# Expert tokens gathered and expert outputs added by indirect DMA in a two-layer encoder with eight experts

## The chip, the cores and the metric

The kernel runs on one core of one Trainium2 chip. The metric is the device time of that core in microseconds, the median of several runs. The core has a matrix engine (TensorE, PE in the profile), a vector engine (VectorE, DVE), a scalar engine (ScalarE, ACT), GpSimd (POOL) and a queue engine (SyncE, SP). Each works through its own list of instructions in order and meets the others at semaphores. SBUF is the memory beside the engines, PSUM the memory that PE writes, in eight banks of 128 x 512 floats, and DRAM is the large one outside. Transfers between DRAM and SBUF are done by 16 DMA engines.

## What is computed

Two encoder layers on 256 tokens of width 1024. The first (dilated attention, dense feed-forward) and the mixer of the second are left as they are. What the change touches is the last sub-layer: a router picks two of eight experts for each token, each expert is a SwiGLU network of width 3584, and the two outputs are added with their gate weights.

```python
def _swiglu(h, w_gate, w_up, w_down):
    return (jax.nn.silu(h @ w_gate) * (h @ w_up)) @ w_down

def _moe_swiglu(h, router_w, router_b, w_gate, w_up, w_down):
    ...
    logits = (t @ router_w).astype(jnp.float32) + router_b.astype(jnp.float32)
    top_logits, top_idx = lax.top_k(logits, TOP_K)
    gates = jax.nn.softmax(top_logits, axis=-1)
    combine = jnp.einsum('tk,tke->te', gates,
                         jax.nn.one_hot(top_idx, N_EXPERTS, dtype=jnp.float32)).astype(h.dtype)
    y = jnp.zeros_like(t)
    for e in range(N_EXPERTS):
        y = y + combine[:, e:e + 1] * _swiglu(t, w_gate[e], w_up[e], w_down[e])
    return y.reshape(B, S, D)
```

After it, `x = layer_norm(ALPHA * x + y)` ends the program.

## The kernel before

**Numbers in two parts.** All weights are float32. PE multiplies in a format called float32r, and every product of a weight and an activation is made of three matmuls: high part by high part, high by low, low by high (the helper `three`, L1203 to L1205). The weights come in units of 128 x 2048 floats, 1 MB each. SP loads a unit into a ring of six buffers, RAW (L368). ACT copies it to HI (L642), which rounds it. DVE subtracts HI from RAW and writes the low part, LOD or LOE (L1072). PE then uses HI and the low part. HI and the low parts are rings of six too. SP may refill a RAW buffer once DVE is through with it: it waits on lo_done. ACT may write a HI buffer once PE is through with the unit six before: it waits on used.

**One expert** is 42 units, numbered here u0 to u41, of 12 matmuls each. u0, u1 are the gate weights of the first 512 columns and u2, u3 the up weights (`expert_in`). Then come seven steps. In each of the first six PE takes two gate units of the next 512 columns, transposes the hidden block EH of the current ones (`hidden_t`, L1523), takes two up units, and takes two down units (`expert_down`). In the last step only the transposes and u40, u41 are left. The first of these steps (u4 to u9) is written out, since it carries the extra work below. The others are a loop on every engine. ACT and DVE have the matching order: ACT the sigmoid, DVE the products with it (L1112, L1117), ACT and DVE the high and low part of the transposed hidden block, EHTH (L672) and EHTL (L1121), which `expert_down` waits for.

**Which tokens.** An expert works on up to 128 slots (CAP). DVE keeps POSC, which holds for each token and expert its slot number or a number that fits none, and its gate weight. `slot_map` copies one expert's columns to CURC (L1062) and compares them with 0 to 127 (L1066). That gives CURS, a matrix of ones and zeros, tokens by slots. `gather` is 16 matmuls in plain float32 that multiply the token rows XG with CURS (L1480). It gives the expert's tokens, transposed, in banks 5 and 6, and ACT and DVE make XEH and XEL of them. It stands at the end of the expert before, between the last transposes and u40. In the written-out step, after `hidden_t`, PE transposes CURS to CURT (L1551) and multiplies CURS with the gate weights (L1553); ACT copies the results to CURT and CG, the gate weight of each slot (L692, L694).

**Bringing results back.** The output of an expert stays in banks 2 and 3 until the next expert has begun. ACT scales it by CG into YH (L657), DVE makes the low part YL (L1093), and PE's `scatter`, eight matmuls between u3 and u4, multiplies CURT with both into banks 4 to 7 (L1490, L1491). DVE adds these to X, the running sum in SBUF (L1103). The last expert's output is sent back at the end in plain float32 (L1597). If an expert has more than 128 tokens, a second pass over all experts runs. It did not run here: the trace holds 336 units, eight times 42.

The order on each engine is written out by hand; no scheduler moves anything. GpSimd has only a handful of plain loads before the experts, and none during them.

Of the kernel before, what the change touches and what calls it, by code (L numbers as in the profile page):

```python
# [5 lines left out]
def hybrid_encoder(nc, t):  # L6
# [57 lines left out]
    with ctx:  # L64
# [63 lines left out]
        YH = at("YH", [P, D], f32r, M1)  # L128
        YL = at("YL", [P, D], f32r, M1 + 4096)
# [17 lines left out]
        POSC = at("POSC", [P, TT, 2, NE + 1], f32, M1 + 11776)  # L147
        CURC = at("CURC", [P, TT, 2], f32, M1 + 11936)
        CNT = at("CNT", [1, 8], f32, M1 + 11968)
        NP_ = at("NP_", [1, 8], i32, M1 + 12000)  # L150
        CG = at("CG", [P, 1], f32, M1 + 12064)
# [68 lines left out]
        yh_done, yl_done, scat_done, acc_done = sem("yh_done"), sem("yl_done"), sem("scat_done"), sem("acc_done")  # L220
# [7 lines left out]
        W, WE = t["w"], t["we"]  # L228
        assert W.shape[0] == U_MOE and WE.shape[1] == EXP_U
# [189 lines left out]
        def _(gp):  # L419
# [6 lines left out]
            for k, (g, b, s, n) in enumerate(norms):  # L426
# [3 lines left out]
                if k == 0:  # L430
# [5 lines left out]
                    gp.dma_start(TRI[:, :], t["c_tri"]).then_inc(r_in, 16)  # L436
                if k == 1:
# [3 lines left out]
                    gp.dma_start(FG[:, :], t["b_fourier_g"][0].rearrange("g d -> (g d)").partition_broadcast(P)  # L441
                                 ).then_inc(b_in, 16)

        @block.scalar
        def _(act):
# [146 lines left out]
            act.wait_ge(r_in, 80)  # L592
# [62 lines left out]
            def y_hi():  # L655
                for half in range(2):
                    nc.scalar.activation(YH[:, half * PW:(half + 1) * PW], PS[:, 2 + half], ACT.Copy,  # L657
                                         scale=CG[:, 0:1]).then_inc(yh_done, 1)

            def expert(q, e, back=None, all_turns=False, early=False, last_one=False):  # L660
# [14 lines left out]
                if back is not None:  # L675
# [3 lines left out]
                    y_hi()  # L679
# [7 lines left out]
                for o in ((7, 8) if back is None else (5, 6, 7, 8)):  # L687
# [3 lines left out]
                act.wait_ge(ct_done, q * NE + e + 1)  # L691
                nc.scalar.activation(CURT[:, :, :].rearrange("p t s -> p (t s)"), PS[:, 5, 0:2 * P],  # L692
                                     ACT.Copy).then_inc(ctt_done, 1)
                nc.scalar.activation(CG[:, :], PS[:, 5, 2 * P:2 * P + 1], ACT.Copy).then_inc(ctt_done, 1)  # L694
# [30 lines left out]
            act.wait_ge(ctt_done, n_pass * (2 * NE))  # L725
            for half in range(2):
                nc.scalar.activation(Y[:, half * PW:(half + 1) * PW], PS[:, 2 + half], ACT.Copy,
                                     scale=CG[:, 0:1]).then_inc(fy_done, 1)
# [4 lines left out]
        def _(dve):  # L733
# [283 lines left out]

            nc.vector.memset(POSC[:, :, 1, :], 0.0).then_inc(acc_done, 4)
            dve.wait_ge(acc_done, 4)
# [33 lines left out]
            link(nc.vector.tensor_scalar(POSC[:, :, 0, 0:NE], rank, -1.0, None, ALU.add))  # L1053

# [5 lines left out]
            def slot_map(e, n):  # L1060

                nc.vector.tensor_copy(CURC[:, :, :], POSC[:, :, :, bass.ds(e, 1)].rearrange("p t k o -> p t (k o)")  # L1062
                                      ).then_inc(cur_col, 1)
# [24 lines left out]

            def y_lo(n):
                for half in range(2):  # L1090
                    cols = slice(half * PW, (half + 1) * PW)
                    dve.wait_ge(yh_done, n + (half + 1))
                    nc.vector.scalar_tensor_tensor(out=YL[:, cols], in0=PS[:, 2 + half], scalar=CG[:, 0:1],  # L1093
                                                   in1=YH[:, cols].bitcast(f32), op0=ALU.mult,
                                                   op1=ALU.subtract).then_inc(yl_done, 1)

            def send_back(n):

                for i in range(4):
                    tt, half = divmod(i, 2)  # L1100
                    x = X[:, tt, half * PW:(half + 1) * PW]
# [613 lines left out]
```

## Time and profile before

| | |
|---|---|
| median of 3 runs | 1529.22 us (1528.53 to 1530.97) |
| the profiled execution | 1528.87 us |
| its span in the trace | 1526.7 us |
| PE busy | 1480.0 us, 97% of the span |
| DVE busy | 1192.3 us, 78% |
| ACT busy | 911.7 us, 60% |
| GpSimd busy | 8.7 us, 1% |
| bytes moved | 439.58 MB, 288 GB/s over the span |

The span is what the instruction records cover; the remaining 2.2 us of the execution lie around it. Busy shares are means over the whole program, so what counts for the change has to be read in the part where the experts run, from about 516 us to 1511 us. Each record of the timeline has its start, its length, engine, line, operation, what it writes and reads, and how many were merged. Matmuls overlap, so the length of one (0.39 us) is more than the distance to the next.

### The profile page before, as it was taken

What the parts mean: (1) busy time and instruction counts of PE and PEld (TensorE: products, weight loads), DVE (VectorE), ACT (ScalarE), POOL (GpSimd) and SP (SyncE); (2) the same over time, 40 slices, a digit from 0 to 9 for tenths busy, and PEclk for the clock granted to TensorE, in tenths of its full rate; (3) what the DMA queues carried; (4) which work ended last, traced back from release to release, by engine and by line L of the source; (5) the groups of instructions that cost most, each with busy time, mean ns of one, the idle gap of its engine ahead of it and who ended that gap; (6) DMA issues with size and microseconds to landing.
All of it is one profiled execution on the core that took longest, in us unless ns stands there. A gap on an engine that the chain in (4) does not pass through costs nothing.

```text
span 1526.7 us, 18962 instructions
## 1 busy us (share of the span) xinstructions
PE 1480.0 (97%) x6888; PEld 1222.3 (80%) x6888; DVE 1192.3 (78%) x938; ACT 911.7 (60%) x730; POOL 8.7 (1%) x19
## 2 busy tenths in 40 slices
PE   8999889999999799999999999999999999999997
PEld 6888777888867688888888888888888888888885
DVE  5445656555486688899899889989889989988995
ACT  5443544443345567677576767766767757676772
POOL 0000010000000000000000000000000000000000
PEclk9999999999999799999999999999999999999999
DMA  9644325554544489899879989989989997998992
GB/s 372 249 181 178 138 90 189 175 190 177 193 172 170 167 313 364 319 363 377 326 302 376 386 302 378 375 310 370 380 320 360 375 375 306 381 381 304 379 371 83
DMA packets 62406, 439.58 MB, mean 288 GB/s; under 512 B 7024, under 2 KB 7152, under 8 KB 10016
## 3 DMA queue, kind: packets, MB, share of 16 engines
q1 hardware_dynamic: 60912, 434.20, 74.4%
q0 software_dynamic: 1456, 4.85, 0.9%
q8 instruction: 26, 0.43, 0.1%
q14 instruction: 12, 0.10, 0.0%
HBM read 437.98 MB, written 1.05 MB: 288 GB/s over the span
## 4 chain that ended last, share of the span: by engine, by line
PE 90%; DVE 6%; ACT 2%; issue 1%; DMA 0%; SPq 0%; ACTq 0%; DVEq 0%
PE PS L1203 27%; PE PS L1205 27%; PE PS L1204 27%; PE PS L1480 2%; PE PS L1523 2%; PE PS L1211 1%; DVE LOE L1072 1%; ACT HI L642 1%; DVE X L846 1%; DVE SM L833 1%; DVE LOD L752 1%; DVE X L850 1%; DMA RAW<-in_w 0%; ACT PR L476 0%; PE PS L1424 0%
## 5 line engine op out<-in xcount | busy, mean ns | idle before, releaser
L642 ACT ACTIVATE HI<-RAW 128x2048 fp32r<-128x2048 f32 x328 | 599.7, 1918 | 2.2 <-PE PS L1205 2.2
L1072 DVE TENSOR_TENSOR LOD<-RAW,HI 128x2048 fp32r<-128x2048 f32 x163 | 368.0, 2286 | 36.1 <-ACT HI L642 36.1
L1072 DVE TENSOR_TENSOR LOE<-RAW,HI 128x2048 fp32r<-128x2048 f32 x165 | 369.2, 2285 | 11.4 <-ACT HI L642 11.4
L1203 PE MATMUL PS<-HI,XEH 128*128 128x512 f32 x896 | 354.4, 396 | 0.4
L1205 PE MATMUL PS<-HI,XEL 128*128 128x512 f32 x896 | 349.6, 390 | 0.0
L752 DVE TENSOR_TENSOR LOD<-RAW,HI 128x2048 fp32r<-128x2048 f32 x71 | 162.5, 2291 | 159.9 <-ACT HI L451 159.9
L451 ACT ACTIVATE HI<-RAW 128x2048 fp32r<-128x2048 f32 x71 | 135.9, 1914 | 190.5 <-PE PS L1205 185.2
L672 ACT ACTIVATE EHTH<-PS 128x512 fp32r<-128x512 f32 x56 | 33.5, 598 | 276.1 <-PE PS L1523 276.1
L1203 PEld LDWEIGHTS PS<-HI,XEH 128*128 128x128 f32 x896 | 168.3, 188 | 36.5 <-DVE LOE L1072 3.3
L1205 PEld LDWEIGHTS PS<-HI,XEL 128*128 128x128 f32 x896 | 168.1, 188 | 36.0
L1204 PE MATMUL PS<-LOE,XEH 128*128 128x512 f32 x480 | 187.1, 390 | 0.0
L1203 PE MATMUL PS<-HI,EHTH 128*128 128x512 f32 x448 | 175.0, 391 | 1.4 <-DVE EHTL L1121 1.4
L1205 PE MATMUL PS<-HI,EHTL 128*128 128x512 f32 x448 | 174.4, 389 | 0.0
L1204 PE MATMUL PS<-LOD,XEH 128*128 128x512 f32 x416 | 161.8, 389 | 0.0
L1203 PE MATMUL PS<-HI,XTH 128*128 128x512 f32 (+1 forms) x384 | 148.6, 387 | 3.9 <-DVE XTL L763 3.9
L1204 PE MATMUL PS<-LOD,XTH 128*128 128x512 f32 (+1 forms) x384 | 146.9, 382 | 0.0
L1205 PE MATMUL PS<-HI,XTL 128*128 128x512 f32 (+1 forms) x384 | 146.8, 382 | 0.0
L1204 PEld LDWEIGHTS PS<-LOE,XEH 128*128 128x128 f32 x480 | 90.3, 188 | 17.4
L1204 PE MATMUL PS<-LOD,EHTH 128*128 128x512 f32 x256 | 99.7, 389 | 0.0
L1203 PEld LDWEIGHTS PS<-HI,EHTH 128*128 128x128 f32 x448 | 84.1, 188 | 18.9 <-DVE EHTL L1121 1.6
L1205 PEld LDWEIGHTS PS<-HI,EHTL 128*128 128x128 f32 x448 | 84.1, 188 | 17.5
L1204 PEld LDWEIGHTS PS<-LOD,XEH 128*128 128x128 f32 x416 | 78.1, 188 | 16.2
(208 smaller groups left out, 1591.3 us busy)
## 6 DMA issues: line engine op xcount, KB each, us to landing
RAW<-in_we SPq DMA_DIRECT2D x334, 1024.0 KB, 7.1
RAW<-in_w SPq DMA_DIRECT2D x71, 1024.0 KB, 4.8
EARLY<-in_we SPq DMA_DIRECT2D x2, 1024.0 KB, 7.7
RAW<-in_w SPq DMA_DIRECT2D x3, 512.0 KB, 8.4
MTF<-in_memt SPq DMA_DIRECT2D x4, 256.0 KB, 7.1
XTF<-in_xt SPq DMA_DIRECT2D x1, 1024.0 KB, 13.9
X<-in_x SPq DMA_DIRECT2D x1, 1024.0 KB, 19.6
LNG<-in_a_ln_g POOLq DMA_DIRECT2D x2, 512.0 KB, 4.4
```

Source lines behind the costliest of these rows:

```text
L451: nc.scalar.activation(HI[:, u % RD], RAW[:, u % R], ACT.Copy).then_inc(hi_done, 1)
L642: nc.scalar.activation(HI[:, split_slot(o)], RAW[:, s], ACT.Copy).then_inc(hi_done, 1)
L672: nc.scalar.activation(EHTH[:, :, :].rearrange("p c s -> p (c s)"), PS[:, 4], ACT.Copy).then_inc(eth_done, 1)
L752: nc.vector.tensor_tensor(LOD[:, u % RD], RAW[:, u % R], HI[:, u % RD].bitcast(f32), ALU.subtract).then_inc(lo_done, 1)
L833: mark(nc.vector.bn_stats(BN[:, tt, 6 * half:6 * half + 6], halves[half]))
L846: mark(nc.vector.scalar_tensor_tensor(out=X[:, tt, cols], in0=src, scalar=MV[:, tt, 0:1], in1=gain[:, cols], op0=ALU.subtract, op1=ALU.mult))
L1072: nc.vector.tensor_tensor(lo_slot(split_slot(o)), RAW[:, s], HI[:, split_slot(o)].bitcast(f32), ALU.subtract).then_inc(lo_done, 1)
L1203: nc.tensor.matmul(out, xh, wh, start=first, stop=False)
L1204: nc.tensor.matmul(out, xh, wl, start=False, stop=False)
L1205: return nc.tensor.matmul(out, xl, wh, start=False, stop=last)
L1480: last = nc.tensor.matmul(PS[:, 5 + c // 4, (c % 4) * P:(c % 4 + 1) * P], XG[:, tt, c * P:(c + 1) * P], CURS[:, tt, :].bitcast(f32), start ...
L1523: last = nc.tensor.transpose(PS[:, 4, i * P:(i + 1) * P], EH[:, i * P:(i + 1) * P], IDN[:, :])
```

## The change

Tokens of experts 1 to 7 no longer come through matmuls. XG is written to DRAM once (xg_rows). For each expert GpSimd issues an indirect DMA that reads the rows named in IDX into XGS, a 128 x 1024 tile, and PE transposes it in eight 128 x 128 pieces (`gathered_t`) in the place of `gather`. Expert 0 keeps the old `gather`.

Outputs of experts 0 to 6 no longer go through CURT. ACT scales them into Y, and GpSimd issues an indirect DMA that adds the 128 rows of Y to rows of acc_rows in DRAM. That array starts as ALPHA times XG and has 128 spare rows for empty slots. Before the end GpSimd reads the sum back to X. The last expert is sent back as before.

Both need row numbers. POSC gets a third column, and a new piece, `slot_rows`, makes gate weight and row number per slot: two small matmuls on PE after u9 (bank 7, two columns), and two small operations on DVE after the low part of u9, which write CG and IDX. CG and IDX have a column for each expert. CURT is made in the last expert only.

```diff
+            def gather(k):
+                gp.wait_ge(ids_done, 2 * (k + 1))
+                gp.wait_ge(gat_done, 2 * k)
+                gp.indirect_dma_start(XGS[:, :], None, XGD[:, :], bass.IndirectOffsetOnAxis(ap=IDX[:, k:k + 1], axis=0),
+                                      bounds_check=S - 1, oob_is_err=False).then_inc(xgs_in, 16)
+            def scatter_add(j):
+                gp.wait_ge(y_done, 2 * (j + 1))
...
+                gp.indirect_dma_start(ACCD[:, :], bass.IndirectOffsetOnAxis(ap=IDX[:, j:j + 1], axis=0), Y[:, :], None,
+                                      compute_op=ALU.add).then_inc(sadd_done, 16)
+            for j in range(NE - 1):
+                gather(j + 1)
+                scatter_add(j)
...
-            def y_hi():
+            def y_out(j):
+                act.wait_ge(ids_done, j * 2 + 2)
+                if not (isinstance(j, int) and j == 0):
+                    act.wait_ge(sadd_done, j * 16)
                 for half in range(2):
-                    nc.scalar.activation(YH[:, half * PW:(half + 1) * PW], PS[:, 2 + half], ACT.Copy,
-                                         scale=CG[:, 0:1]).then_inc(yh_done, 1)
+                    nc.scalar.activation(Y[:, half * PW:(half + 1) * PW], PS[:, 2 + half], ACT.Copy,
+                                         scale=CG[:, bass.ds(j, 1)]).then_inc(y_done, 1)
...
+            link(nc.vector.tensor_tensor(POSC[:, :, 2, 0:NE], ROWC[:, 1:1 + TT].unsqueeze(2).to_broadcast([P, TT, NE]),
+                                         POSC[:, :, 0, 0:NE], ALU.subtract))
...
+            def slot_rows(n):
+                dve.wait_ge(sm_done, n + 1)
+                nc.vector.tensor_copy(CG[:, bass.ds(n, 1)], PS[:, 7, 0:1]).then_inc(ids_done, 1)
+                nc.vector.tensor_tensor(IDX[:, bass.ds(n, 1)], PS[:, 7, 1:2], ROWC[:, 0:1], ALU.add
+                                        ).then_inc(ids_done, 1)
...
-                    y_lo(back * 2)
...
-                    send_back(back * 4)
...
-                dve.wait_ge(ct_done, tn + 1)
-                slot_map(e + 1, tn + (q + 1))
+                if not last_one:
+                    slot_map(e + 1, tn + 1)
                 lo_expert(ub, 9)
+                if not last_one:
+                    slot_rows(tn + 1)
                 with dve.Fori(2, STEPS) as p:
...
+            def slot_rows(n):
+                pe.wait_ge(cur_done, (n + 1) * TT)
...
+                for tt in range(TT):
+                    last = nc.tensor.matmul(PS[:, 7, 0:2], CURS[:, tt, :].bitcast(f32), CURC[:, tt, 1:3],
+                                            start=(tt == 0), stop=(tt == TT - 1))
+                last.then_inc(sm_done, 1)
+            def gathered_t(k):
+                pe.wait_ge(xgs_in, k * 16)
+                for c in range(KC):
+                    last = nc.tensor.transpose(PS[:, 5 + c // 4, (c % 4) * P:(c % 4 + 1) * P],
+                                               XGS[:, c * P:(c + 1) * P], IDN[:, :])
...
-                if back is not None:
-                    pe.wait_ge(yl_done, back * 2 + 2)
-                    scatter()
...
                 expert_down(ub, 8, True, False)
+                if not last_one:
+                    slot_rows(tn + 1)
                 with pe.Fori(2, STEPS) as p:
...
                 if not last_one:
-                    gather((tn + (q + 2)) * TT)
+                    gathered_t(tn + 1)
                 pe.wait_ge(etl_done, st + STEPS)
                 expert_down(ub, EXP_U - 2, False, True)
```

The order of the instructions on PE at the end of an expert, before u40. Before:

```order
L1523 MATMUL PS<-IDN,EH 128x128 [waits eh_done]
L1523 MATMUL PS<-IDN,EH 128x128 x3
L1477 ISA
L1480 MATMUL PS<-CURS,XG 128x128 [waits cur_done]
L1480 MATMUL PS<-CURS,XG 128x128 x15
L1511 REGISTER_ALU [waits etl_done]
L1203 MATMUL PS<-HI,EHTH 128x512 [waits lo_done]
```

and changed (ISA and REGISTER_ALU set the numbers that a wait compares with, L1254 is the old L1203):

```order
L1585 MATMUL PS<-IDN,EH 128x128 [waits eh_done]
L1585 MATMUL PS<-IDN,EH 128x128 x3
L1549 REGISTER_ALU
L1551 MATMUL PS<-IDN,XGS 128x128 [waits xgs_in]
L1551 MATMUL PS<-IDN,XGS 128x128 x7
L1573 REGISTER_ALU [waits etl_done]
L1254 MATMUL PS<-HI,EHTH 128x512 [waits lo_done]
```

Between the transposes of the hidden block and the first matmul of u40, which waits for EHTL, 16 matmuls have become eight transposes.

The order on PE from the last matmul of u9 into the loop (u10). Before:

```order
L1205 MATMUL PS<-HI,EHTL 128x512
L1560 UNCONDITIONAL_BRANCH
L1560 ISA
L1499 ISA [waits egs_done]
L1203 MATMUL PS<-HI,XEH 128x512 [waits lo_done]
```

and changed:

```order
L1256 MATMUL PS<-HI,EHTL 128x512
L1539 ISA
L1541 ISA [waits cur_done]
L1543 MATMUL PS<-CURC,CURS 128x2 [waits ids_done]
L1543 MATMUL PS<-CURC,CURS 128x2
L1619 UNCONDITIONAL_BRANCH
L1619 ISA
L1561 ISA [waits egs_done]
L1254 MATMUL PS<-HI,XEH 128x512 [waits lo_done]
```

The two matmuls of `slot_rows` now stand behind u9 and ahead of u10; the ones with CURS that stood before u6 are gone in experts 0 to 6.

The order on DVE at the same place: the slot map, the low part of u9, and the low part of u10, which is the first instruction of the loop. Before:

```order
L1062 ISA [waits ct_done]
L1062 COPY CURC<-POSC 128x4
L1064 REGISTER_ALU
L1066 TENSOR_SCALAR CURS<-IOT,CURC 128x128 [waits cur_col]
L1066 TENSOR_SCALAR CURS<-IOT,CURC 128x128
L1071 REGISTER_ALU
L1072 TENSOR_TENSOR LOD<-RAW,HI 128x2048 [waits hi_done]
L1149 UNCONDITIONAL_BRANCH
L1149 ISA
L1072 TENSOR_TENSOR LOD<-RAW,HI 128x2048 [waits hi_done]
```

and changed (L1134 is the old L1072):

```order
L1133 REGISTER_ALU
L1134 TENSOR_TENSOR LOD<-RAW,HI 128x2048 [waits hi_done]
L1127 REGISTER_ALU [waits sm_done]
L1127 COPY CG<-PS 128x1
L1128 REGISTER_ALU
L1128 TENSOR_TENSOR IDX<-PS,ROWC 128x1
L1197 UNCONDITIONAL_BRANCH
L1197 ISA
L1134 TENSOR_TENSOR LOD<-RAW,HI 128x2048 [waits hi_done]
```

Between the low parts of u9 and u10 DVE now waits for sm_done, which PE gives at the end of `slot_rows`, behind u9.

## Rows read from the trace of the kernel before

**Rows 1.** The page, busy time of PE: busy us (share), instructions.
```profile
PE 1480.0 (97%) x6888; PEld 1222.3 (80%) x6888; DVE 1192.3 (78%) x938; ACT 911.7 (60%) x730; POOL 8.7 (1%) x19
```
**Rows 2.** Stretches: us, busy us of each engine (instructions), granted clock, DMA share, GB/s.
```profile
883.00:1007.00 124.00, 123.95 (x581) 102.97 (x580) 111.80 (x74) 86.20 (x62) 0.00 (x0) 1.00 0.92 355
800.00:830.00 30.00, 30.00 (x138) 24.83 (x137) 28.06 (x18) 20.30 (x15) 0.00 (x0) 1.00 0.99 385
763.00:769.00 6.00, 6.00 (x28) 4.96 (x27) 4.32 (x3) 4.73 (x5) 0.00 (x0) 1.00 0.09 11
```
**Rows 3.** The chain that ended last, two ends of an expert: start us, us, what.
```profile
759.33 3.57 PE PS L1480 x32
...
883.35 3.57 PE PS L1480 x32
```
**Rows 4.** Timeline of PE, first step of expert 3: start us, us, what.
```profile
903.46 0.39 PE L1490 MATMUL PS<-YH,CURT 128*128 128x512 f32 x1
...
905.28 0.39 PE L1203 MATMUL PS<-HI,XEH 128*128 128x512 f32 x1
...
910.72 0.60 PE L1523 MATMUL PS<-IDN,EH 128*128 128x128 f32 x4
911.16 0.38 PE L1551 MATMUL PS<-IDN,CURS 128*128 128x128 f32 x2
911.38 0.50 PE L1553 MATMUL PS<-CURC,CURS 128*128 128x1 f32 x4
911.74 0.48 PE L1203 MATMUL PS<-HI,XEH 128*128 128x512 f32 x1
...
922.75 0.39 PE L1203 MATMUL PS<-HI,XEH 128*128 128x512 f32 x1
```
**Rows 5.** Timeline of PE at the end of expert 1.
```profile
758.73 0.60 PE L1523 MATMUL PS<-IDN,EH 128*128 128x128 f32 x4
...
759.16 3.74 PE L1480 MATMUL PS<-CURS,XG 128*128 128x128 f32 x32
...
762.65 0.48 PE L1203 MATMUL PS<-HI,EHTH 128*128 128x512 f32 x1
```
**Rows 6.** Timeline at the end of expert 7, which has no gather.
```profile
1502.92 0.60 PE L1523 MATMUL PS<-IDN,EH 128*128 128x128 f32 x4
1503.56 0.60 ACT L672 ACTIVATE EHTH<-PS 128x512 fp32r<-128x512 f32 x1 [4.87 <-PE PS L1523]
1504.19 0.69 DVE L1121 TENSOR_TENSOR EHTL<-PS,EHTH 128x512 fp32r<-128x512 f32 x1 [3.98 <-ACT EHTH L672]
...
1504.93 0.50 PE L1203 MATMUL PS<-HI,EHTH 128*128 128x512 f32 x1 [1.41 <-DVE EHTL L1121]
```
**Rows 7.** Timeline of DVE, first step of expert 3.
```profile
902.16 0.68 DVE L1112 TENSOR_TENSOR ESIG<-PS,ESIG 128x512 f32<-128x512 f32 x1
...
915.75 0.16 DVE L1062 COPY CURC<-POSC 128x4 f32 x1
915.95 0.48 DVE L1066 TENSOR_SCALAR CURS<-IOT,CURC 128x128 fp32r<-128x128 f32 x2
916.35 4.49 DVE L1072 TENSOR_TENSOR LOD<-RAW,HI 128x2048 fp32r<-128x2048 f32 x2
920.75 0.69 DVE L1117 TENSOR_TENSOR EH<-PS,ESIG 128x512 f32<-128x512 f32 x1
```
**Rows 8.** Loads of the experts' units (L368), from issue to landing.
```profile
DMA to landing us min/median/max: 4.7/7.1/8.8
```
**Rows 9.** Timeline of DVE and of GpSimd while GpSimd issues plain loads.
```profile
219.60 2.29 DVE L752 TENSOR_TENSOR LOD<-RAW,HI 128x2048 fp32r<-128x2048 f32 x1 [1.38 <-ACT HI L451]
...
219.58 0.91 POOL L432 DMA_DIRECT2D RW<-in_b_router_w  x1
```
**Rows 10.** Stretches as in Rows 2, where PE had stalled between layers.
```profile
240.00:245.00 5.00, 4.14 (x11) 3.27 (x12) 3.49 (x3) 0.57 (x2) 0.09 (x1) 0.66 0.62 223
430.00:436.00 6.00, 3.89 (x21) 2.84 (x20) 4.59 (x7) 3.09 (x4) 1.60 (x3) 1.00 0.69 245
```

More of the change, by code:

```diff
@@ L228, in hybrid_encoder @@
         W, WE = t["w"], t["we"]
+        XGD, ACCD = t["xg_rows"], t["acc_rows"]
         assert W.shape[0] == U_MOE and WE.shape[1] == EXP_U
@@ L690, in expert @@
                 sigmoid(ub, st + 1, 5)
[L691 to L694, printed above, removed]
+                if last_one or q == 1:
+                    act.wait_ge(ct_done, 1 if q == 0 else e + 2)
+                    nc.scalar.activation(CURT[:, :, :].rearrange("p t s -> p (t s)"), PS[:, 5, 0:2 * P],
+                                         ACT.Copy).then_inc(ctt_done, NE if q == 0 else 1)
                 hi_expert(ub, te, 9, all_turns)
@@ L1060, in slot_map @@
             def slot_map(e, n):
+                if not (isinstance(n, int) and n == 0):
+                    dve.wait_ge(sm_done, n)
                 nc.vector.tensor_copy(CURC[:, :, :], POSC[:, :, :, bass.ds(e, 1)].rearrange("p t k o -> p t (k o)")
@@ L1087, in gathered_lo @@
                                             ALU.subtract).then_inc(xel_done, 1)
[L1089 to L1101, printed above, removed]
-                    dve.wait_ge(scat_done, n + (i + 1))
-                    nc.vector.tensor_tensor(x, x, PS[:, 4 + i], ALU.add).then_inc(acc_done, 1)
             def expert(q, e, back=None, early=False, last_one=False):
@@ L1484, in gather @@
                         last.then_inc(gat_done, 1)
-            def scatter():
-                for i in range(4):
-                    tt, half = divmod(i, 2)
-                    cols = slice(half * PW, (half + 1) * PW)
-                    nc.tensor.matmul(PS[:, 4 + i], CURT[:, tt, :], YH[:, cols], start=True, stop=False)
-                    nc.tensor.matmul(PS[:, 4 + i], CURT[:, tt, :], YL[:, cols], start=False, stop=True
-                                     ).then_inc(scat_done, 1)
+            def slot_rows(n):
+                pe.wait_ge(cur_done, (n + 1) * TT)
+                if not (isinstance(n, int) and n == 0):
+                    pe.wait_ge(ids_done, n * 2)
+                for tt in range(TT):
+                    last = nc.tensor.matmul(PS[:, 7, 0:2], CURS[:, tt, :].bitcast(f32), CURC[:, tt, 1:3],
[6 more added lines that the diff above has]
+                                               XGS[:, c * P:(c + 1) * P], IDN[:, :])
+                    if c % 4 == 3:
+                        last.then_inc(gat_done, 1)
             def expert_in(ub, o, k0, bank):
@@ L1544, in expert @@
                 expert_in(ub, 5, 4, 0)
-                if back is not None:
-                    pe.wait_ge(acc_done, back * 4 + 8)
                 hidden_t(st)
-                pe.wait_ge(cur_done, (tn + (q + 1)) * TT)
-                for tt in range(TT):
-                    nc.tensor.transpose(PS[:, 5, tt * P:(tt + 1) * P], CURS[:, tt, :].bitcast(f32), IDN[:, :])
-                for tt in range(TT):
-                    last = nc.tensor.matmul(PS[:, 5, TT * P:TT * P + 1], CURS[:, tt, :].bitcast(f32),
-                                            CURC[:, tt, 1:2], start=(tt == 0), stop=(tt == TT - 1))
-                last.then_inc(ct_done, 1)
+                if last_one or q == 1:
+                    pe.wait_ge(cur_done, (tn + 1) * TT)
+                    for tt in range(TT):
+                        last = nc.tensor.transpose(PS[:, 5, tt * P:(tt + 1) * P], CURS[:, tt, :].bitcast(f32),
+                                                   IDN[:, :])
+                    last.then_inc(ct_done, 1)
                 expert_in(ub, 6, 0, 1)
@@ L1576, in _ @@
             gather(TT)
+            slot_rows(0)
             expert(0, 0)
@@ L1584, in _ @@
                 pe.wait_ge(xel_done, GATHERS)
-                gather((NE + 2) * TT)
+                slot_rows(NE)
+                gathered_t(NE)
                 with pe.Fori(0, NE) as e:
@@ L1635, in _constants @@
         "c_low": np.ascontiguousarray(low),
+        "c_rows": np.stack([s + idx] + [tt * p + idx - s for tt in range(tiles)], 1).astype(np.float32),
     }
```

76 lines of the change are left out of this document (57 added, 19 removed).

## The prediction, made before the changed kernel was timed

> **What bounds the kernel now.** I read the page first. PE is busy 97% of the span [rows 1], so the question is whether its time is matmul issue or waiting. The stretch of one expert answers it: PE 123.95 of 124.00 us at full clock, DVE 111.80, ACT 86.20, the DMA engines 0.92 [rows 2]. The chain of waits agrees: the gather at one expert's end begins at 759.33 us and the one at the next expert's end at 883.35, so an expert lasts 124.02 us [rows 3]. Within it every piece of PE work taken out shortens the program, as long as nothing else is late. Three things can be late: the low parts from DVE, the hidden block's low part EHTL, and the weight units from DRAM. DVE is at 90% there. Its lead over PE is what the reader should look for: the low part of u10 is the second in the merged row that starts at 916.35 and ends at 920.84, and PE starts u10 at 922.75 [rows 4, 7]. That is 1.9 us of lead, less than the 2.29 us that one low part takes. So DVE may not stand still there.
>
> I cost by starts of matmuls, not by their lengths. A 128x512 matmul in a run takes 0.227 us from start to start: 8 of them fill 903.46 to 905.28 [rows 4]. A unit of 12 takes 2.72 us.
>
> **What goes from PE.**
> - The scatter, eight matmuls, 1.82 us [rows 4], in experts 1 to 7: 12.7 us. Does it leave a hole? u4 needs the product of DVE's L1112, which ends at 902.84 [rows 7], before the scatter began at 903.46. So u4 can move up. DVE also loses YL and four additions to X, and has the low parts of u5 and u6 earlier.
> - The two transposes to CURT, 911.16 to 911.38, 0.22 us [rows 4], in experts 0 to 6: 1.5 us.
> - The gather. It starts 0.43 us after the hidden transposes, and u40 starts 3.92 us after them, at 762.65 against 758.73 [rows 5]. Eight transposes cost two times the 0.44 us that four take (910.72 to 911.16 [rows 4]), so u40 could start after 0.44 + 0.88 = 1.32 us. But u40 also waits for EHTH and EHTL, which the gather has covered. Expert 7 has no gather and shows the bare chain: 1502.92 to 1504.93, 2.01 us [rows 6]. So u40 starts after 2.01 us, not 1.32; 0.69 us is a new stall, and 3.92 - 2.01 = 1.91 us is saved at seven ends: 13.4 us.
>
> Sum: 27.6 us gone.
>
> **What stays the same.** `slot_rows` on PE has the same four records as L1553 before, 0.36 us from start to next start [rows 4]; it is moved from before u6 to behind u9. Expert 7 loses one, the start gains one. ACT's copies to CURT and CG go, YH becomes Y at the same size.
>
> **What DVE's new wait costs.** This is the term that decides. DVE's low part of u10 stands behind the two small operations of `slot_rows`, and these wait for PE to be through with u9 and its own two matmuls. PE goes on to u10 at once and finds no low part. Count from the start of PE's `slot_rows`: its result is there after 0.50 us, the length of the merged row of L1553 [rows 4]. DVE starts 0.03 us later. The two small operations and the entry into the loop: from a small copy to the next start is 0.20 us (915.75 to 915.95 [rows 7]), so I take 0.5 us for two and the branch that follows them; the bounds are 0.3 and 0.9, as no row shows a branch on an idle DVE. Then the low part, 2.29 [rows 9], and 0.05 to PE (1504.19 + 0.69 to 1504.93 [rows 6]). That is 3.37 us. PE would have started u10 after 0.36, so it loses 3.0 us. u11 follows by 0.1 us: DVE does the hidden product between them, 0.6 us from start to start, and the low part of u11 comes 2.2 + 0.6 = 2.8 us after that of u10 where PE needs it after 2.72. From then on DVE gains: a step costs it six low parts at 2.2 and three products at 0.6, 15.0 us, where PE takes six units and the transposes, 16.8 us. So it is one stall of 3.1 us in each of experts 0 to 6: 21.7 us. Bounds 2.8 and 4.0 each.
>
> Does DVE also arrive late before that? With the scatter gone PE would reach u9's matmuls about 2.0 us earlier, and DVE is rid of two YL parts and four additions (0.6 us each from start to start) there. By the same counting the low part of u9 ends about 1.2 us before PE wants it. DVE then stands idle for more than 4 us. I count nothing here.
>
> **GpSimd and the DMA engines.** A gather is issued about 28 us into an expert and used some 90 us later; a scatter has a whole expert until the next. Latency is covered: loads on this part of the program land after 4.7 to 8.8 us [rows 8]. If that cover failed, PE would stand at `gathered_t`. What counts is the DMA engines' time. The weights of an expert are 42 units of 128 x 2048 x 4 bytes, 44.0 million bytes, at up to 385 GB/s [rows 2]: 114.4 us. A gather reads at most 0.52 million bytes, a scatter reads and writes 1.6 million at most: 5.5 us at the same rate. Together 119.9 us, and an expert will last about 123. It fits, also because the engines stand idle at the end of an expert: 0.09 busy in 763 to 769 [rows 2]; a scatter is issued right after that, a gather just when DVE's stand has stopped the loads. I count 0, bounds 0 and the price in rival 2. GpSimd builds these transfers itself. While it issued plain loads, DVE's low part took 2.29 us as always [rows 9], so I count nothing for DVE. The Trainium skill, in "Advanced Engine Details and Errata", GPSIMD Details, says that GpSimd shares a read and a write interface with DVE and conflicts with DVE operations of two SBUF inputs, which the low parts are; rows 9 show no such loss for plain loads, and no run here shows it for indirect ones.
>
> **Small things.** One more linked operation of DVE before expert 0, 0.2 us; `slot_rows` for expert 0 at half clock, 0.2 us more than later; two more waits ahead of Y on ACT, on the way to u2, some 0.05 us seven times. Together 0.75 us. The writes of xg_rows and acc_rows, 2.6 million bytes at the start, and the read back of X some 100 us before it is used are beside other work.
>
> **Sum.** 1528.87 - 27.6 + 21.7 + 0.75 = 1523.7 us for an execution like the profiled one. The median of the runs is 0.35 us above that one, so I forecast 1524.0 us, 5.2 us or 0.34% faster. An expert from 1 to 6 then lasts 124.02 - 1.82 - 0.22 - 1.91 + 3.1 + 0.05 = 123.2 us. About 0.2%, 3.1 us, is what a measurement of this kernel can tell from no change. The bounds of the stall alone (2.8 to 4.0) give 1521.9 to 1530.3.
>
> **Rivals.**
> 1. DVE's stand is dearer: the entry to the loop, waits and small operations cost 0.9 us or more instead of 0.5, or u11 and u12 stall as well. At 3.9 us for each expert, the gain is 27.6 - 27.3 - 0.75, nothing: about 1529. For it: the lead of DVE is only 1.9 us now, and no row shows the branch bare. Against: all other rows of the sum have been counted in full.
> 2. The change ends slower because the weight stream becomes the bound. Place: the loads of u6 to u10, issued while the scatter into DRAM runs, since a transfer that adds has to read, add and write its rows. By counting, about 5 us of all 16 engines are free there before ACT gets a unit too late for DVE and PE. From there each further microsecond is lost in seven experts. If adding runs at a third of the plain rate, 12 us, the loss is 7 us seven times, 49 us: about 1573; at 8 us, about 1545, which I take as its time. For it: the engines are 0.92 busy, and landing already takes up to 8.8 us where the shortest is 4.7 [rows 2, 8]. Against: 385 GB/s for 30 us [rows 2]. The Trainium skill, "DMA: Bandwidth & Descriptors", Specifications, puts a core's share of DRAM at about 358 GB/s; by that the weights alone would take 123.0 us of an expert's 124.0 and with 2.1 million bytes more 128.9, some 34 us slower in all. The trace shows 385 in rows 2, above it.
> 3. The clock. PE's granted clock fell to 0.66 in 240 to 245, after stalls between layers, but stayed 1.00 in 430 to 436 where PE was busy only 3.89 of 6.00 us [rows 10]. A 3 us stall could do the first. It would cost some 5 us at 0.66, 1.7 us, seven times 12: about 1536.
> 4. More is gained: `slot_rows` at its lower bound and a stall that each expert now has before u2 gone as well. Seven times 0.3 and seven times 0.3: about 1519.
>
> **Chances.** The forecast 0.58, with 1521 to 1526 as its own range; rival 1 0.17; rival 2 0.10; rival 3 0.06; rival 4 0.09. Faster by over 0.2% (below 1526.2): forecast and rival 4, 0.67. Within 0.2% (to 1532.3): rival 1 but for a little, and the mild end of rival 2, 0.18. Slower: the rest, 0.15. The range 1518 to 1532 holds the forecast, rival 1 and most of rival 4: 0.8 and a little.
>
> **What would show it.** In the changed kernel's trace: no L1490 or L1491; L1480 once, before expert 0; eight transposes of XGS at each end, u40 2.0 us after the hidden transposes and waiting for EHTL about 0.7 us. PE idle 2.7 to 3.3 us seven times before u10, released by the low part (L1134), with DVE idle over 4 us before L1127, released by the matmul in L1543. If that last wait is missing or short, my largest cost is wrong. If PE waits at the XGS transposes, GpSimd's latency is not covered. If ACT's HI waits on a RAW load, the DMA engines are the bound, rival 2. An expert should last 123.2 us; an L1134 row longer than 2.3 us near GpSimd's issues would show a shared port at work.

## The result, and the profile of the changed kernel

| | us |
|---|---|
| before, median of 20 runs | 1528.91 (1527.1 to 1531.28) |
| changed, median of 20 runs | 1538.56 (1532.33 to 1541.03) |
| ratio, with its 95% interval | 1.0059 (1.0051 to 1.0066) |
| profiled execution of the changed kernel | 1537.18, span 1535.3 |
| predicted | 1524.0, range 1518 to 1532 |

The change makes the kernel 0.6% slower, where a gain of 0.34% was forecast. The time lies above the range.

The page of the changed kernel, its busy times and the first group of matmuls (for columns see [rows 1]; a group has the idle time before it and what ended most of it at its end):

```profile
PE 1462.4 (95%) x6650; PEld 1201.3 (78%) x6650; DVE 1167.5 (76%) x910; ACT 910.3 (59%) x715; POOL 41.8 (3%) x41
...
L1254 PE MATMUL PS<-HI,XEH 128*128 128x512 f32 x896 | 361.0, 403 | 21.3 <-DVE LOD L1134 19.7
```

PE is busy 17.6 us less than in [rows 1] and yet the program is longer. The waits of PE from 516 us on say where the idle time is (us in total, times, longest):

```profile
PE PS L1254 <- DVE LOD L1134: 19.7, 7, 2.9
PE PS L1254 <- DVE EHTL L1167: 4.3, 7, 0.6
...
PE PS L1254 <- DVE LOE L1134: 1.5, 5, 0.3
```

Seven waits for the low part of u10, and seven short ones before u40: these are the two waits that the prediction had. Here is the first, on PE and then on DVE, in expert 4 (timelines, columns as in [rows 4]):

```profile
1048.60 0.50 PE L1543 MATMUL PS<-CURC,CURS 128*128 128x2 f32 x4
1052.00 0.80 PE L1254 MATMUL PS<-HI,XEH 128*128 128x512 f32 x1 [2.90 <-DVE LOD L1134]
1052.60 0.63 PE L1255 MATMUL PS<-LOD,XEH 128*128 128x512 f32 x1
1053.02 0.63 PE L1256 MATMUL PS<-HI,XEL 128*128 128x512 f32 x1
```

```profile
1049.22 0.16 DVE L1127 COPY CG<-PS 128x1 f32 x1 [4.67 <-PE PS L1543]
1049.33 0.16 DVE L1128 TENSOR_TENSOR IDX<-PS,ROWC 128x1 f32 x1
1049.65 2.29 DVE L1134 TENSOR_TENSOR LOD<-RAW,HI 128x2048 fp32r<-128x2048 f32 x1 [0.17 <-issue]
```

The wait goes as forecast: DVE idle 4.67 us, two small operations, 2.29 us for the low part, and u10 at 1052.00 where PE could have had it at 1048.60 + 0.36 = 1048.96. That is 3.04 us. But look at the rows behind it. Matmuls that took 0.39 us before take 0.63, and follow each other after 0.43 us in place of 0.227. The table of stretches gives the reason (columns as in [rows 2], the granted clock is the third number from the end):

```profile
1050.00:1052.00 2.00, 0.00 (x0) 0.00 (x0) 2.00 (x2) 0.00 (x0) 1.72 (x1) 0.77 0.12 49
1052.00:1054.00 2.00, 2.00 (x5) 1.61 (x6) 2.00 (x2) 0.00 (x0) 0.86 (x1) 0.50 0.52 86
1054.00:1056.00 2.00, 2.00 (x6) 1.53 (x5) 2.00 (x2) 0.00 (x0) 0.00 (x0) 0.50 0.92 387
1056.00:1058.00 2.00, 2.00 (x6) 1.60 (x5) 2.00 (x2) 0.00 (x0) 0.00 (x0) 0.53 1.05 344
1058.00:1060.00 2.00, 2.00 (x10) 1.61 (x9) 2.00 (x2) 0.00 (x0) 0.00 (x0) 1.00 1.02 393
```

Here the granted clock falls while PE stands, and PE works at the lower of its two levels, 1.2 GHz, from 1052.0 to about 1058.0. In these six microseconds it starts 14 matmuls, which at 0.227 us would take 3.2. (A row of the table also counts matmuls that began before it.) PE is 100% busy in these rows: a busy share doesn't show this loss, only the clock column does.

It doesn't happen everywhere. In expert 0 PE stands almost as long, 2.74 us by the same count, and the clock stays (timeline of PE, and the stretch):

```profile
550.90 0.50 PE L1543 MATMUL PS<-CURC,CURS 128*128 128x2 f32 x4
554.00 0.50 PE L1254 MATMUL PS<-HI,XEH 128*128 128x512 f32 x1 [2.59 <-DVE LOD L1134]
```

```profile
553.00:556.00 3.00, 2.00 (x9) 1.64 (x10) 3.00 (x3) 0.00 (x0) 1.90 (x1) 1.00 0.24 44
```

In this execution the clock fell behind the stand of experts 2 to 6 and of no other. From the start of u10 to the next transposes of EH, PE needs 5.69 us in experts 0 and 1, and 7.22, 8.24, 8.35, 8.34 and 8.36 us in experts 2 to 6. So the slow stretches cost 1.5 us in expert 2 and 2.55 to 2.67 in each of the next four: 12.1 us. In expert 2 the clock fell only about 1.2 us after u10 had started, so a fall doesn't have to begin within the stand. The gathering DMAs mark the same place of each expert, so their distances show it whole (timeline of GpSimd):

```profile
552.57 2.33 POOL L462 DMA_INDIRECT XGS<-xg_rows,IDX  x1 [35.83 <-DVE IDX L1128]
675.48 2.38 POOL L462 DMA_INDIRECT XGS<-xg_rows,IDX  x1 [26.24 <-DVE IDX L1128]
798.94 2.62 POOL L462 DMA_INDIRECT XGS<-xg_rows,IDX  x1 [26.41 <-DVE IDX L1128]
924.11 2.58 POOL L462 DMA_INDIRECT XGS<-xg_rows,IDX  x1 [26.40 <-DVE IDX L1128]
1050.28 2.58 POOL L462 DMA_INDIRECT XGS<-xg_rows,IDX  x1 [26.41 <-DVE IDX L1128]
1176.54 2.58 POOL L462 DMA_INDIRECT XGS<-xg_rows,IDX  x1 [26.40 <-DVE IDX L1128]
```

122.9 and 123.5 us where the clock stayed (123.2 was forecast, 124.02 is the kernel before [rows 3]), then 125.2, 126.2 and 126.3.

The rest of an expert kept to the forecast. Its end, in expert 3 (timeline of PE, beside [rows 5, 6]):

```profile
1012.66 0.60 PE L1585 MATMUL PS<-IDN,EH 128*128 128x128 f32 x4
1013.10 1.04 PE L1551 MATMUL PS<-IDN,XGS 128*128 128x128 f32 x8
...
1014.75 0.49 PE L1254 MATMUL PS<-HI,EHTH 128*128 128x512 f32 x1 [0.62 <-DVE EHTL L1167]
```

u40 starts 2.09 us after the hidden transposes (forecast 2.01, before 3.92). The transposes of XGS never wait. From issue to landing the gathering DMAs take these times, and the adding ones 7.8, 8.4 and 9.2:

```profile
DMA to landing us min/median/max: 7.4/7.9/8.0
```

### The profile page after: what moved, and what is told of

Its sections match the earlier page's. It is cut to its first block, busy times and chain, and to the rows that moved or that the text cites. A ratio compares the mean times of both kernels' runs of the same rounds, so it can differ in the third digit from the quotient of the medians.

```text
span 1535.3 us, 18477 instructions
## 1 busy us (share of the span) xinstructions
PE 1462.4 (95%) x6650; PEld 1201.3 (78%) x6650; DVE 1167.5 (76%) x910; ACT 910.3 (59%) x715; POOL 41.8 (3%) x41
## 4 chain that ended last, share of the span: by engine, by line
PE 88%; DVE 8%; ACT 3%; issue 1%; DMA 0%; SPq 0%; ACTq 0%; DVEq 0%
PE PS L1254 28%; PE PS L1256 27%; PE PS L1255 27%; PE PS L1585 2%; PE PS L1262 1%; DVE LOE L1134 1%; DVE LOD L1134 1%; ACT HI L689 1%; DVE X L897 1%; DVE SM L884 1%; DVE LOD L803 1%; DVE X L901 1%; ACT PR L523 0%; DMA RAW<-in_w 0%; PE PS L1475 0%
## 5 line engine op out<-in xcount | busy, mean ns | idle before, releaser
L1134 DVE TENSOR_TENSOR LOD<-RAW,HI 128x2048 fp32r<-128x2048 f32 x163 | 368.7, 2286 | 36.8 <-ACT HI L689 36.0
L1134 DVE TENSOR_TENSOR LOE<-RAW,HI 128x2048 fp32r<-128x2048 f32 x165 | 369.5, 2286 | 26.5 <-ACT HI L689 26.5
L1254 PE MATMUL PS<-HI,XEH 128*128 128x512 f32 x896 | 361.0, 403 | 21.3 <-DVE LOD L1134 19.7
L1256 PE MATMUL PS<-HI,XEL 128*128 128x512 f32 x896 | 354.2, 395 | 0.0
L1254 PEld LDWEIGHTS PS<-HI,XEH 128*128 128x128 f32 x896 | 171.4, 191 | 59.2 <-DVE LOD L1134 20.7
L1254 PE MATMUL PS<-HI,EHTH 128*128 128x512 f32 x448 | 175.1, 391 | 5.7 <-DVE EHTL L1167 5.7
L1255 PE MATMUL PS<-LOD,XEH 128*128 128x512 f32 x416 | 166.7, 401 | 0.0
L1254 PE MATMUL PS<-HI,XTH 128*128 128x512 f32 (+1 forms) x384 | 148.4, 387 | 3.9 <-DVE XTL L814 3.9
L1254 PEld LDWEIGHTS PS<-HI,EHTH 128*128 128x128 f32 x448 | 84.0, 188 | 24.7 <-issue 5.1
L1255 PEld LDWEIGHTS PS<-LOD,XEH 128*128 128x128 f32 x416 | 81.4, 196 | 17.0
```

What stands on the lines that cost most here:

```text
L1134: nc.vector.tensor_tensor(lo_slot(split_slot(o)), RAW[:, s], HI[:, split_slot(o)].bitcast(f32), ALU.subtract).then_inc(lo_done, 1)
L1254: nc.tensor.matmul(out, xh, wh, start=first, stop=False)
L1255: nc.tensor.matmul(out, xh, wl, start=False, stop=False)
L1256: return nc.tensor.matmul(out, xl, wh, start=False, stop=last)
```

## Experiments

In what follows "the stand" is PE's wait before u10. Its length is counted by starts of matmuls unless the text says "by the waits": the waits of the profile show 0.15 us less in the changed kernel. "The experts' part" is the time in a trace from the first transposes of EH in expert 0 to the last ones in expert 7. It leaves out what comes before, which took from 537.3 to 540.1 us in the nine traces. Two sets of kernels ran, each beside the kernel before on the same chip (median 1528.12 us of 19 runs for the first four, 1529.31 of 7 for the last three).

**1. The same transfers without the stand.** The first pass of DVE's loop is written out, and the reading of `slot_rows` stands behind it; PE isn't touched.

```diff
                 lo_expert(ub, 9)
-                if not last_one:
-                    slot_rows(tn + 1)
-                with dve.Fori(2, STEPS) as p:
+                later_step(2)
+                if not last_one:
+                    slot_rows(tn + 1)
+                with dve.Fori(3, STEPS) as p:
+                    later_step(p)
```

> The changed kernel with DVE's two small operations of slot_rows moved one step later (behind the low part of u15 instead of u9), so that DVE never waits for PE's slot_rows; all work, all transfers and PE's order are the same. Theory (DVE's stand stalls PE seven times by 3.0 to 3.4 us, and the stalls let PE's clock fall to 1.2 GHz for about 6 us, 1.7 to 2.9 us more in five of seven experts): all of it goes, 22 + 12.5 us, about 1503 to 1505 us, granted clock 1.00 through the experts, an expert of about 120.2 us. Rival A (the added transfers and GpSimd's issues are what slows the experts from the third on): the stall of 3 us goes, but the other 13 us stay, about 1516. Rival B (with PE faster the weight stream becomes the bound): an expert of 122 us or more, ACT waiting on RAW loads, about 1515 to 1520.

Measured: 1501.16 us, ratio 0.9834 (0.9817 to 0.985). PE's waits from 516 to 1500 us, and the stretch of one expert:

```profile
PE PS L1259 <- DVE EHTL L1167: 5.7, 8, 1.4
PE PS L1259 <- DVE LOE L1134: 1.5, 5, 0.3
```

```profile
1007.00:1131.00 124.00, 122.80 (x559) 101.02 (x558) 111.55 (x73) 89.27 (x64) 3.90 (x2) 1.00 0.96 367
```

The wait on LOD is gone and the clock is 1.00. One read of two columns, in another place, is worth 34 us: the ratios 1.0059 and 0.9834 differ by 0.0225 of 1528 us, and the experts' part is 938.3 us in place of 971.9, 33.6 less. Both are near the forecast stands (7 x 3.1 = 21.7) with the slow stretches (12.1), 33.8. The other terms of the prediction are tested too: 1528.12 - 27.6 + 0.75 = 1501.3, and the median is 1501.2. That it agrees to 0.1 us is in part luck. In the experts' part the gain is 964.3 - 938.3 = 26.0 us, where 27.6 less 0.35 for ACT's waits was forecast, and the profiled execution had a start 1.35 us shorter than that of the kernel before. The ratio gives 1.5 us less gain than the medians; one of the four runs was at 1505.4.

**2. The same stand, with PE kept at work.** 13 matmuls whose result nobody reads stand in the hole. They change no start by themselves, if PE has nothing to do there anyway.

```diff
                 if not last_one:
                     slot_rows(tn + 1)
+                    for _i in range(13):
+                        nc.tensor.matmul(PS[:, 6], XEH[:, 0, :], XEH[:, 0:4, :].rearrange("p c s -> p (c s)"),
+                                         start=True, stop=True)
                 with pe.Fori(2, STEPS) as p:
```

> The changed kernel with 13 matmuls of 128x512 on PE behind slot_rows, 2.95 us by 0.227 each, whose result in bank 6 nobody reads. They fill the hole in which PE stood before u10 and take nothing else away. Theory (the clock falls because PE stands still there): the clock stays at 2.4 GHz, no slow stretch behind u10, and the kernel gains the 12.6 us that the slow stretches cost in the profile: about 1525 to 1527 us, near the 1524 forecast. Rival (the clock falls for another reason, such as the load of the chip or the indirect transfers, or the missing time is lost to transfers): the time stays at 1538 or grows.

Measured: 1525.46 us (10 runs), ratio 0.9985 (0.9975 to 0.9994). Timeline of PE in expert 4, and the stretch of one expert:

```profile
1045.15 0.50 PE L1543 MATMUL PS<-CURC,CURS 128*128 128x2 f32 x4
1045.52 3.25 PE L1620 MATMUL PS<-XEH 128*128 128x512 f32 x13
1048.61 0.45 PE L1254 MATMUL PS<-HI,XEH 128*128 128x512 f32 x1
```

```profile
1007.00:1131.00 124.00, 123.08 (x561) 101.27 (x559) 108.48 (x71) 85.87 (x60) 4.15 (x2) 1.00 0.94 363
```

u10 comes 3.46 us after `slot_rows`, even a little later than the 3.40 of the changed kernel; still the kernel is 0.0074 of 1528 us, 11.3 us, faster than the changed one (the spans differ by 11.5, the experts' parts by 12.0). Apart from the filling itself the traces show one difference, the clock. It is the cleanest measure of the failed term. It also says what the change gives when the clock stays: 0.15% faster by this ratio and 0.3% by that of experiment 4, where I had forecast 0.34. The experts' parts of these two are 4.5 and 4.8 us shorter than that of the kernel before.

**3. The stand in the kernel before.** DVE waits there until PE is through with u9, and then does two small copies, in experts 0 to 6. Nothing else is changed, and there is no indirect DMA.

```diff
                 slot_map(e + 1, tn + (q + 1))
                 lo_expert(ub, 9)
+                if not last_one and q == 0:
+                    dve.wait_ge(used, ub + 10)
+                    nc.vector.tensor_copy(SM[:, 150:151], SM[:, 144:145])
+                    nc.vector.tensor_copy(SM[:, 151:152], SM[:, 145:146])
                 with dve.Fori(2, STEPS) as p:
```

> The kernel before, with only DVE's stand added: behind the low part of u9 DVE waits until PE is through with u9 and makes two small copies, in experts 0 to 6. No indirect transfer, no other change. Theory: seven stalls of about 2.9 us and u11's 0.3, 22 us, and behind them slow stretches of 1.7 to 2.9 us in most of the experts, 7 to 17 us: 1558 to 1568 us, with a granted clock of about 0.5 for some 6 us behind u10. Rival (the clock needs the transfers or the other changes to fall): 1551, clock 1.00 throughout the experts.

Measured: 1554.46 us, ratio 1.0173 (1.0156 to 1.019), between the rival's 1551 and the theory's 1558 to 1568. Timeline of PE in expert 3, and the stretches behind it:

```profile
932.58 0.39 PE L1209 MATMUL PS<-HI,EHTL 128*128 128x512 f32 x1
935.67 0.50 PE L1207 MATMUL PS<-HI,XEH 128*128 128x512 f32 x1 [2.70 <-DVE LOD L1072]
```

```profile
934.00:936.00 2.00, 0.33 (x1) 0.30 (x2) 2.00 (x2) 0.00 (x0) 0.00 (x0) 1.00 0.00 0
936.00:938.00 2.00, 2.00 (x8) 1.62 (x7) 2.00 (x2) 0.00 (x0) 0.00 (x0) 0.73 0.48 127
938.00:940.00 2.00, 2.00 (x6) 1.52 (x6) 2.00 (x2) 0.00 (x0) 0.00 (x0) 0.50 0.99 406
940.00:942.00 2.00, 2.00 (x10) 1.62 (x9) 2.00 (x2) 0.00 (x0) 0.00 (x0) 0.92 0.91 369
```

The stand alone brings the low clock, with no indirect DMA in the program. But it came behind only three of the seven stands (experts 1, 3 and 5), began about 1.2 us after u10 and lasted some 3.4 us, not 6, as in expert 2 of the changed kernel; the three cost 4.6 us together. Seven stands of 2.75 to 2.88 us are 20 us, which with 4.6 leaves 1.7 of the 26.3 us to smaller things. So the mechanism is shown, and its size isn't a constant: I had expected the changed kernel's size here and missed.

**4. Half the filling.** As experiment 2, with six matmuls, so that PE stands some 1.3 us by the waits, where the changed kernel has 2.6 to 2.9.

```diff
-                    for _i in range(13):
+                    for _i in range(6):
```

> As e2_filled_stall with 6 matmuls, 1.36 us, so that PE stands still for about 1.6 us instead of 3. Theory: fewer slow stretches or none, 1525 to 1532 us; if the clock falls at the shorter stand as at the longer, 1538.

Measured: 1523.99 us (10 runs), ratio 0.997 (0.9961 to 0.998). PE's waits, and the two stretches at expert 4's stand:

```profile
PE PS L1254 <- DVE LOD L1134: 9.2, 7, 1.4
```

```profile
1045.00:1049.00 4.00, 2.61 (x12) 1.82 (x11) 4.00 (x3) 0.19 (x1) 2.58 (x1) 1.00 0.22 51
1049.00:1053.00 4.00, 4.00 (x20) 3.15 (x19) 4.00 (x3) 0.00 (x0) 0.00 (x0) 1.00 0.92 364
```

Seven stands of 1.1 to 1.4 us by the waits, and no slow stretch. The ratio is that of my forecast, 1524.0 to 1529.2 being 0.9966. The time is 1.5 us under experiment 2, but the experts' parts differ by only 0.3 us; most of it lies ahead of the experts, in code that both kernels share. u10 comes as late here as in the changed kernel, at full clock throughout, so this run also prices the late u10 and u11 alone: the experts' part is 959.6 us, 21.3 more than in experiment 1, where 21.7 was forecast.

**5. ACT's new waits moved.** Experiment 1, and in it the two waits and the scaling into Y stand two high parts later on ACT. This was meant to take the growth of the wait before u2, and to be the best version.

```diff
                     hi_expert(ub, te, 1, all_turns)
-                    act.wait_ge(used, ub)
-                    y_out(back)
                     hi_expert(ub, te, 2, all_turns)
                     hi_expert(ub, te, 3, all_turns)
+                    act.wait_ge(used, ub)
+                    y_out(back)
```

> e1_late_read with ACT's scaling into Y moved behind the high parts of u2 and u3, so that the high part of u2 does not stand behind it; the banks it reads are not written again before u8. Theory: the stall before u2, 0.33 to 0.7 us by starts in the traces, goes in seven experts, 2.3 to 4.5 us less than e1_late_read's 1501.2: about 1497 to 1499. Rival (DVE or the weight stream is the next bound at once, so the gain is given back): 1501.

Measured: 1498.94 us, ratio 0.9802 (0.9786 to 0.9818). PE's waits on LOE (the 1.5 us of experiment 1) are gone:

```profile
PE PS L1259 <- DVE EHTL L1167: 5.7, 8, 1.4
PE PS L1661 <- issue: 1.2, 1, 1.2
```

This version beats both kernels, by 2.0% the one before. Against experiment 1 the ratios differ by 0.0032, 5 us, with intervals that overlap; the traces show a span 2.9 us shorter, 1496.2 to 1499.1, and 1.5 us of these waits less. The experts' part, which leaves out the differences at the program's start, went from 938.3 to 934.7 us, 3.6 less, within the 2.3 to 4.5 expected. That is one execution of each, so the size of this step is known only as a few microseconds.

**6. Adding DMAs alone.** Experiment 1 with the old `gather` in the place of `gathered_t`, and without the gathering DMAs.

```diff
                 if not last_one:
-                    gathered_t(tn + 1)
+                    gather((tn + 2) * TT)
```

> e1_late_read with the tokens of all experts fetched as before, by 16 matmuls of gather in the place of the transposes, and no gathering transfer; outputs are still added in memory by indirect DMA. It prices one half of the change. Theory: each of seven ends costs 3.92 us from the hidden transposes to u40 instead of 2.01, so 13.4 us more than e1_late_read's 1501.2: about 1514.5. Rival (the gathering transfers cost time elsewhere): less than 1512. Rival (the transposes save their whole 2.6 us): 1519.5.

Measured: 1516.51 us, ratio 0.9913 (0.9896 to 0.9929). Against experiment 1 that is 0.0079 of 1529 us, so the gathering part is worth 12.1 us (12.9 by the experts' parts), where 13.4 was forecast. What is left, scatter and CURT less the small things, is 0.0087 of 1529, 13.3 us, where 12.7 + 1.5 - 0.75 = 13.45 was forecast.

**7. Three times the gathering DMAs.** Experiment 1, each gather issued three times, the next one when the one before has landed. PE waits for the third; that line is left out here.

```diff
-                gp.indirect_dma_start(XGS[:, :], None, XGD[:, :], bass.IndirectOffsetOnAxis(ap=IDX[:, k:k + 1], axis=0),
-                                      bounds_check=S - 1, oob_is_err=False).then_inc(xgs_in, 16)
+                for i in range(3):
+                    gp.indirect_dma_start(XGS[:, :], None, XGD[:, :],
+                                          bass.IndirectOffsetOnAxis(ap=IDX[:, k:k + 1], axis=0),
+                                          bounds_check=S - 1, oob_is_err=False).then_inc(xgs_in, 16)
+                    gp.wait_ge(xgs_in, 16 * (3 * (k - 1) + i + 1))
```

> e1_late_read with each gathering transfer made three times, one after the other, into the same tile, so that the data stays the same. It adds two transfers of up to 0.5 MB and 2.3 us of GpSimd work for each to every expert. Theory (transfers are covered by other work): within 2 us of e1_late_read's 1501.2. Rival (the weight stream is at its limit): each costs its transfer time, 1.4 us twice in seven experts, 1515 to 1521.

Measured: 1503.59 us, ratio 0.9828 (0.9811 to 0.9844), the same as experiment 1; the experts' part is 938.5 us against 938.3. The issues (line, count, ns least/median/most):

```profile
L463 POOL DMA_INDIRECT XGS<-xg_rows,IDX x21: 992/1867/3043, 563.6 to 1306.7; - x21
```

Fourteen more transfers of half a megabyte cost nothing that can be measured. The DMA engines aren't the bound in this kernel, and an indirect read of this size isn't either, when one is under way at a time. What an adding DMA costs by itself wasn't tried: it can't be issued twice without changing the sum.

## Why the prediction was wrong

**The step that failed** is "So it is one stall of 3.1 us in each of experts 0 to 6: 21.7 us". The stall is there, at its place, from its cause, and has its size: 3.04 us in expert 4 and 2.74 in expert 0 by starts, and u10 and u11 together then take 0.1 us more than in experiment 1 (5.69 against 5.59), as forecast. What I left out of the term is what PE does after it. I took the matmuls behind the stall at their 0.227 us. They ran at 1.2 GHz for up to 6 us behind five of the seven stalls, which cost 12.1 us in the profiled execution and 11.3 us between the changed kernel and experiment 2. The term is 34 us, not 21.7, against 27.6 us of gain.

**Rival 3 was what happened.** I had its mechanism and its time (1536, measured 1538.6), and gave it 0.06. Two things went wrong there. I read [rows 10] as one for and one against, by the busy share. The waits of PE inside those two stretches are alike (timelines of PE, kernel before):

```profile
238.79 1.09 PE L1211 MATMUL PS<-IDN,X 128*128 128x128 f32 x8 [1.13 <-DVE X L850]
240.86 0.69 PE L1203 MATMUL PS<-HI,XTH 128*128 128x512 f32 x1 [0.98 <-DVE XTL L763]
...
432.79 1.09 PE L1211 MATMUL PS<-IDN,X 128*128 128x128 f32 x8 [1.13 <-DVE X L850]
434.86 0.50 PE L1203 MATMUL PS<-HI,XTH 128*128 128x512 f32 x1 [0.98 <-DVE XTL L763]
```

The same two waits, 1.13 and 0.98 us, brought the clock down in one place and not in the other. So the second row didn't speak against a fall behind a stand of 3 us; both together said that much shorter waits can already bring one, and not each time. The same trace has a stand of 4.35 us, before the transposes of XG at 502.65, and the clock of 500 to 502 is 0.60. With falls seen behind both and no 3 us stand seen without one, 0.06 was far too little. And I priced a fall at 0.66 for 5 us, 1.7 us; the rows of expert 4 show 0.50 for 6 us, 2.7 us net. At seven falls mine was 12 us, and five at the measured prices came to the same sum by luck.

**The gains.** Scatter, CURT and gather taken out were 27.6 us. Experiment 1 shows their sum right to 0.1 us by the medians, in part by luck, and to 1.5 by the ratio. Its experts' part is 1.2 us short of the forecast gain, which is the growth of the wait before u2 (below). Experiment 6 shows both parts right to about 1 us, less than the interval of a ratio; u40 came 0.08 us later than forecast in the row shown. [Rows 6] had been the right model for the end of an expert without its gather: the new wait for EHTL is 0.6 us in each of seven experts.

**The size of DVE's wait.** I took 0.5 us for the small operations and the branch. From the copy at 1049.22 to the low part at 1049.65 it is 0.43 us in expert 4, and 0.21 and 0.20 in experts 0 and 1, under my lower bound of 0.3; that is most of why their stands are shorter. DVE was idle 4.67 us before it ("over 4" was forecast). Rival 1, a dearer stand of 3.9 us, is out: none was longer than 3.07. The time of rival 4 was summed a little low: 1524.0 less 4.2 is 1519.8, not 1519.

**Rival 2, the weight stream.** Out for the time: PE never waits at the XGS transposes, and the threefold gather costs nothing. My sign for this rival, ACT's HI waiting on a RAW load, did come, 10.0 us in all, and the DMA engines were still not the bound; the sign was a bad one. Of PE's waits those that could come from it, on LOE, are at most 0.3 us long. The changed kernel's page has this group:

```profile
L689 ACT ACTIVATE HI<-RAW 128x2048 fp32r<-128x2048 f32 x328 | 602.1, 1916 | 13.1 <-DMA RAW<-in_we 10.0
```

Experiment 1 moved 367 GB/s over 124 us, against 355 in [rows 2], and was much faster. The Trainium skill, "DMA: Bandwidth & Descriptors", Specifications, gives a core's share of DRAM as about 358 GB/s; by that figure the weights of an expert alone would take an estimated 123.0 us, but experiment 1's expert took 120.5 us, with one core at work, and the measurement decides.

**The shared port.** GpSimd is at a gather's issue from 1050.28 to 1052.86, and DVE's low part beside it, 1049.65 to 1051.94, takes 2.29 us as always [rows 9]. So DVE loses nothing. GpSimd does: in experiment 7 the four gathers that no low part of DVE ran beside took it 0.99 us each, and the other seventeen 1.1 to 3.0 us (timeline of GpSimd, expert 4):

```profile
1056.94 0.99 POOL L463 DMA_INDIRECT XGS<-xg_rows,IDX  x1 [9.43 <-DMA XGS<-xg_rows,IDX]
1066.13 3.00 POOL L463 DMA_INDIRECT XGS<-xg_rows,IDX  x1 [8.20 <-DMA XGS<-xg_rows,IDX]
```

Beside the first DVE had operations with an input in PSUM, beside the second it made low parts all the time. This fits the conflict of GpSimd with DVE operations of two SBUF inputs, of which the Trainium skill speaks in "Advanced Engine Details and Errata", GPSIMD Details, with GpSimd as the side that waits. That the port is the reason is not shown, and the time costs the program nothing.

**Small things** were 0.75 us forecast. Span against forecast is 1535.3 to 1521.5, 13.8 us; the slow stretches take 12.1, and 1.2 us is the wait before u2, which grew from 0.33 to 0.57 us in five experts: ACT's two new waits ahead of Y, which I had at 0.05. Experiment 5 took it away.

**What stays open.** Why five stands of seven brought the low clock in the changed kernel and three in experiment 3, and not the others. In the changed kernel the length sorts them: the five of 3.04 to 3.07 us fell, the two of 2.73 and 2.74 didn't. In experiment 3 it doesn't: of two stands of 2.75 us one fell, and of five of 2.85 to 2.88 us two. So the length may play a part but doesn't settle it. The two short waits between the layers, which no version touches, say more. In all nine traces they are 1.11 to 1.16 us and 0.97 or 0.98 us long; at the first place (about 240 us) the clock fell in four of the nine, at the second (about 433 us) in three. The same work with the same waits falls in one execution and not in another.

The wide spread of the changed kernel's runs (1532.3 to 1541.0, 8.7 us, twice that of the one before) goes with the clock. Its mean granted clock is on record for each run: 0.983 to 0.985 in the four fastest, 0.979 in the nine slowest, and 0.989 to 0.993 in 26 runs of the kernel before. That the runs differ in the number of falls, or in their length, is argued from this; only one execution has a trace. The Trainium skill, "TensorE: Matmul & The Clock Gate", Part 1, reports a like spread from run to run for the slow matmuls at a kernel's start (6, 11 or 14 in runs of one kernel).

## What to carry to other kernels

A stall of PE has two prices: its own length, and what the matmuls behind it cost if the clock falls. Here 3 us of standing became up to 5.8 us, the price differed from run to run, and the cheapest cures were to move one small read on the helper engine behind its next deadline, or, where a stall can't be moved, to give PE something to do in it. When a change takes work off the bounding engine, look at what each new semaphore wait stands in front of on the other engines: the gain of 27.6 us was all there, and one wait in the wrong place cost 34.

## What the runs showed of the hardware

- After a stand of 2.7 to 3.1 us the granted clock fell to 0.50 (1.2 GHz) in eight of the fourteen stands of two profiled executions, for 3.4 to 6 us of work at full load. After stands of 1.1 to 1.4 us by the waits (seven) it did not, and with matmuls in the hole (seven) neither. That isn't a safe length: two waits of 1.1 and 1.0 us, 2 us apart, brought it at 7 of 18 places in the nine traces.
- At 1.2 GHz a 128x512 matmul follows the last after 0.43 us, at 2.4 GHz after 0.227; a slow stretch cost 1.5 to 2.7 us.
- An indirect DMA of 128 rows of 4 KB occupied GpSimd for 2.3 to 2.6 us as a gather and 1.6 us as an add into DRAM; they landed after 7.4 to 8.0 and 7.8 to 9.2 us, while the core moved some 352 to 357 GB/s. With no low part of DVE beside it the issue of a gather took 0.99 us (experiment 7).
